# Layer 1's memory K/V projection, moved into the pairs of chunk attention: 18 matmuls in each pair, in two groups

## The edit

Layer 1's K/V projection of the memory (192 matmuls) leaves its place behind the output projection. 48 of its matmuls now stand among the first two pairs' scores, and 18 in each of the eight pairs: six behind the first turned block, twelve ahead of the last scores. Two PSUM banks, 6 and 7 at first and then 6 alone, hold its sums, so the turned blocks have two banks instead of three until the last two pairs. GpSimd splits the memory and six of the eight weight pieces; ScalarE copies the sums out, and the keys' norms are taken after chunk attention. Pieces of the output projection are now loaded behind those of the K/V projection. Scores are made in parts between the turned blocks, copies alternate between ScalarE and VectorE, and some buffers are laid out anew so that layer 1's keys and values keep until cross-attention.

The core of the diff:

```diff
-        SERIES = {"norm": ("n0", "m", "x0", "f0", "c", "x1", "f1"), "back": ("mo", "kv0", "xq0", "xo0", "d0", "ca", "co", "kv1", "xq1", "xo1", "d1")}
+        SERIES = {"norm": ("n0", "m", "x0", "f0", "c", "x1", "f1"), "back": ("mo", "kv0", "xq0", "xo0", "d0", "ca", "kv1", "co", "xq1", "xo1", "d1")}
...
         PIECE0 = len(panels)
         for i in range(2):
             add_pieces(f"abo{i}", A["ab_w_out"], 512 * i)
+        add_kv(0)
         add_xa_ffn(0)
         for i in range(6):
             add_pieces(f"ca{i}", A["c_w_qkv"], 512 * i)
+        add_kv(1)
         for i in range(2):
             add_pieces(f"cao{i}", A["c_w_out"], 512 * i)
         add_xa_ffn(1)
...
-        def mem_split_act(a):
-            a.wait_ge(sem("mem_kept"), after("mem_kept", 1))
-            a.wait_ge(sem("c_o"), CH // 2)
-            a.activation(mem_T1[0], memT, ACT.Copy).then_inc(sem("mem_hi"), 1)
-
-        def mem_split_dve(v):
-            v.wait_ge(sem("mem_hi"), 1)
-            v.tensor_tensor(mem_T1[1], memT, mem_T1[0].bitcast(F32), ALU.subtract).then_inc(sem("mem_lo"), 1)
+        def mem_split_pool(g):
+
+            g.wait_ge(sem("mem_kept"), after("mem_kept", 1))
+            g.wait_ge(sem("ca_turned"), 8)
+            g.wait_ge(sem("c_mask"), after("c_mask", 4))
+            link(g, g.tensor_copy(mem_T1[0], memT), "mem_hi")
+            g.tensor_tensor(mem_T1[1], memT, mem_T1[0].bitcast(F32), ALU.subtract).then_inc(sem("mem_lo"), 1)
+            g.wait_ge(sem("mem_lo"), 1)
...
+        def kv1_pe(pe, j, i, kh, ks=range(4)):
+
+            n = MT * j + i
+            if kh == 0 and ks[0] == 0:
+                if n == 0:
+                    pe.wait_ge(sem("mem_lo"), 1)
+                if n >= 2:
+                    kv1_copied(pe, n - 1)
+            w = take_split(pe, f"kv1{j}_{kh}", 4)
+            for k in ks:
+                kk = 4 * kh + k
+                ins = product(pe, ps[:, KV1_BANK[n], :], of(mem_T1, kk, slice(i * P, (i + 1) * P)), of(w, k), kk == 0, kk == KT - 1)
+            if ks[-1] == 3:
+                if i == MT - 1:
+                    ins.then_inc(panel_used, 1)
+                elif kh == 1:
+                    ins.then_inc(sem("kv1_mm"), 1)
+
+        def kv1_part_pe(pe, f):
+
+            n, q = MT + f // 4, f % 4
+            kv1_pe(pe, n // MT, n % MT, q // 2, range(2 * (q % 2), 2 * (q % 2) + 2))
+
+        def kv1_ended_act(a, f):
+
+            if f % 4 == 3:
+                kv1_copy_act(a, MT + f // 4)
...
+        def kv1_copy_act(a, n):
+
+            j, i = n // MT, n % MT
+            kv_wait(a, 1, j, i)
+            if j < 2:
+                a.activation(xk_rows[1][:, i, j * 512:(j + 1) * 512], ps[:, KV1_BANK[n], :], ACT.Copy).then_inc(sem("kv1_raw"), 1)
+            else:
+                a.activation(xv[1][:, i, (j - 2) * 512:(j - 1) * 512], ps[:, KV1_BANK[n], :], ACT.Copy).then_inc(sem("kv1_v"), 1)
...
+        def kv1_norms_act(a):
+
+            a.wait_ge(sem("kv1_raw"), 4)
+            sqrt_table(a)
+            for n in range(8):
+                i, h = n // XH, n % XH
+                if n >= 4:
+                    a.wait_ge(sem("kv1_sq"), after("kv1_sq", n - 3))
+                a.activation(k1_junk[:, (n % 4) * 256:(n % 4 + 1) * 256], xk_rows[1][:, i, h * XD:(h + 1) * XD], ACT.Square,
+                             accum_out=kss[:, i, h:h + 1]).then_inc(sem("kv1_sq"), 1)
+            a.wait_ge(sem("kv1_sq"), after("kv1_sq", 8))
+            a.activation(kr, kss, ACT.Sqrt, bias=pcol("eps"), scale=1.0 / XD).then_inc(sem("kv1_rt"), 1)
...
-        def ca_scores_pe(pe, m):
-            if m == 0:
-                pe.wait_ge(sem("c_Ta"), 8)
-                pe.wait_ge(sem("c_Tv"), 8)
-            else:
-                pe.wait_ge(sem("c_s2"), 8 * m)
-            for n, i in enumerate(CA_ROWS):
+        def ca_scores_pe(pe, m, part):
+            if part[0] == 0:
+                if m == 0:
+                    pe.wait_ge(sem("c_Ta"), 8)
+                    pe.wait_ge(sem("c_Tv"), 8)
+                else:
+                    pe.wait_ge(sem("c_s2"), 8 * m)
+            for n in part:
+                i = CA_ROWS[n]
                 if n == 3:
...
+        def p_bank(g):
+            return 4 + g % 2 if g < 48 else (4, 5, 0, 1, 2, 3)[(g - 48) % 6]
+
+        def ca_turn_p_pe(pe, m, blocks):
+            for n in blocks:
                 s, e = n // 2, n % 2
                 g = 8 * m + n
-                if g >= 3:
-                    pe.wait_ge(sem(COPY[(g - 3) % 8][0]), 4 * ((g - 3) // 8) + COPY[(g - 3) % 8][1])
+                if 50 <= g < 54:
+                    pe.wait_ge(sem("c_s2"), 4 * CH)
+                elif g >= 2:
+                    before = g - 6 if g >= 54 else g - 2
+                    pe.wait_ge(sem(COPY[before % 8][0]), 4 * (before // 8) + COPY[before % 8][1])
                 for i in range(s, TT):
                     if s == 0:
                         pe.wait_ge(sem(RESCALE[i][0]), after(RESCALE[i][0], RESCALE[i][1] * (2 * m + e) + RESCALE[i][2]))
-                    ins = pe.transpose(ps[:, 4 + g % 3, i * P:(i + 1) * P], p_c(m, e, i)[:, s * P:(s + 1) * P], ident)
+                    ins = pe.transpose(ps[:, p_bank(g), i * P:(i + 1) * P], p_c(m, e, i)[:, s * P:(s + 1) * P], ident)
                 ins.then_inc(sem("c_tr"), 1)
...
-            ca_scores_pe(pe, 0)
-            ca_scores_pe(pe, 1)
+            for m in range(MT):
+                ca_scores_pe(pe, m, (0, 1, 2))
+                kv1_pe(pe, 0, m, 0, range(0, 2))
+                ca_scores_pe(pe, m, (3,))
+                kv1_pe(pe, 0, m, 0, range(2, 4))
+            for i in range(MT):
+                kv1_pe(pe, 0, i, 1)
             for m in range(CH // 2):
-                ca_turn_p_pe(pe, m)
-                if m + 2 < CH // 2:
-                    ca_scores_pe(pe, m + 2)
+                more = m + 2 < CH // 2
+                ca_turn_p_pe(pe, m, (0,))
+                kv1_part_pe(pe, 3 * m)
+                ca_turn_p_pe(pe, m, (1, 2, 3, 4))
+                if more:
+                    ca_scores_pe(pe, m + 2, (0,))
+                ca_turn_p_pe(pe, m, (5, 6))
+                if more:
+                    ca_scores_pe(pe, m + 2, (1, 2))
+                ca_turn_p_pe(pe, m, (7,))
+                kv1_part_pe(pe, 3 * m + 1)
+                kv1_part_pe(pe, 3 * m + 2)
+                if more:
+                    ca_scores_pe(pe, m + 2, (3,))
                 ca_values_pe(pe, m)
...
+            split["a"] = upto("kv13_1")
+            kv1_copy_act(a, 0)
+            kv1_copy_act(a, 1)
             for m in range(CH // 2):
+                def exps(e, js):
+                    if m + 1 < CH // 2:
+                        for j in js:
+                            exp(m + 1, e, CA_EXP[j])
+
                 if m + 1 < CH // 2:
                     a.wait_ge(sem("c_max"), m + 2)
-                for e in range(2):
-                    for j in range(4):
-                        if m + 1 < CH // 2:
-                            exp(m + 1, e, CA_EXP[j])
-                        n = 4 * e + j
-                        if COPY[n][0] == "c_pa":
-                            ca_copy(a, m, n)
+                exps(0, (0, 1))
+                ca_copy(a, m, 0)
+                exps(0, (2, 3))
+                kv1_ended_act(a, 3 * m)
+                ca_copy(a, m, 2)
+                exps(1, (0, 1))
+                ca_copy(a, m, 4)
+                exps(1, (2, 3))
+                ca_copy(a, m, 6)
+                if m + 1 == CH // 2:
+                    pieces_hi(a, "cao0_0")
+                kv1_ended_act(a, 3 * m + 1)
+                kv1_ended_act(a, 3 * m + 2)
                 a.wait_ge(sem("c_o"), m + 1)
...
             sums(0)
+            pieces_lo(v, "kv10_1")
             sums(1)
             rescale(0, 0)
             rescale(0, 1)
+            split["v"] = upto("kv13_1")
             for m in range(CH // 2):
                 if m > 0:
                     out_lo(m - 1)
-                for n in range(8):
-                    if COPY[n][0] == "c_pv":
-                        ca_copy(v, m, n)
-                    if n == 4 and m + 1 < CH // 2:
-                        rescale(m + 1, 0)
+                ca_copy(v, m, 1)
+                if m + 1 < CH // 2:
+                    rescale(m + 1, 0)
+                ca_copy(v, m, 3)
+                ca_copy(v, m, 5)
                 if m + 2 < CH // 2:
-                    sums(m + 2)
+                    sums(m + 2, rest=False)
+                ca_copy(v, m, 7)
+                if m + 2 < CH // 2:
+                    sums(m + 2, first=False)
                 if m + 1 < CH // 2:
                     rescale(m + 1, 1)
+            v.wait_ge(sem("w_lo"), nth(where["kv13_1"]) + 1)
+            pieces_lo(v, "cao0_0")
             out_lo(CH // 2 - 1)
+            pieces_lo(v, "cao0_1")
...
+            def piece(name, masked):
+                n = where[name]
+                g.wait_ge(sem("c_mask"), after("c_mask", 2 * masked))
```

(125 more changed lines are left out.)

58 lines of the change are left out of this document (31 added, 27 removed).

## The computation

```python
mem_n = rms_norm(mem, mem_norm_g)
...
        x = x + chunk_attention(rms_norm(x, c_norm_g[i]), c_w_qkv[i], c_w_out[i],
                                c_q_norm_g[i], c_k_norm_g[i], c_rel_bias[i])
    x = x + memory_cross_attention(rms_norm(x, xa_norm_g[layer]), mem_n, xa_w_q[layer],
                                   xa_w_kv[layer], xa_w_out[layer],
                                   xa_q_norm_g[layer], xa_k_norm_g[layer])
    x = x + swiglu(rms_norm(x, f_norm_g[layer]), f_w_gate[layer], f_w_up[layer], f_w_down[layer])
...
def memory_cross_attention(h, mem_n, w_q, w_kv, w_out, q_g, k_g):
    q = rms_norm((h @ w_q).reshape(bsz, seq, XA_HEADS, XA_HEAD_DIM), q_g)
    kv = (mem_n @ w_kv).reshape(bsz, n_mem, 2, XA_HEADS, XA_HEAD_DIM)
    k = rms_norm(kv[:, :, 0], k_g)
    v = kv[:, :, 1]
```

## Baseline

| what | value |
|---|---|
| time, median of 3 runs | 1730.71 us (1730.12 to 1730.98) |
| profiled execution: its own time | 1731.64 us |
| profiled execution: span | 1729.8 us |
| TensorE busy | 1652.7 us (96%) |
| TensorE weight loads busy | 1349.1 us (78%) |
| VectorE busy | 776.0 us (45%) |
| ScalarE busy | 622.8 us (36%) |
| GpSimd busy | 228.4 us (13%) |
| mean granted TensorE clock | 0.987 |

### Its profile

One profiled execution on the slowest core, in us unless ns is written; L12 is line 12 of the kernel. 1 busy time (PEld: TensorE's weight loads), 2 busy tenths in 40 slices (PEclk: granted clock), 3 DMA queues, 4 the chain that ended last, 5 costly groups with the idle time before them and its releaser, 6 DMA issues.

```text
span 1729.8 us, 22605 instructions
## 1 busy us (share of the span) xinstructions
PE 1652.7 (96%) x9358; PEld 1349.1 (78%) x9358; DVE 776.0 (45%) x1011; ACT 622.8 (36%) x1006; POOL 228.4 (13%) x305
## 2 busy tenths in 40 slices
PE   5989989999999999999999997899999999999999
PEld 4778788777878788888888885478786878888887
DVE  4668335544444444442235437944354444444222
ACT  6542333344433322221124336634353432222110
POOL 3863034010000211110000000000000011111000
PEclk9999899999999999999999998999999999999999
DMA  6610112134212333332222231213411233333221
GB/s 205 128 49 14 60 52 75 38 111 144 74 49 74 97 97 97 97 97 97 98 97 87 94 112 37 86 42 132 143 49 49 73 100 96 96 97 97 97 98 73
DMA packets 146802, 151.85 MB, mean 88 GB/s; under 512 B 8865, under 2 KB 109345, under 8 KB 146593
## 3 DMA queue, kind: packets, MB, share of 16 engines
q1 hardware_dynamic: 146720, 150.69, 28.0%
HBM read 147.53 MB, written 3.15 MB: 87 GB/s over the span
## 4 chain that ended last, share of the span: by engine, by line
PE 87%; DVE 7%; ACT 3%; issue 2%; DMA 0%; SPq 0%; POOL 0%; DVEq 0%; ACTq 0%
PE ps L325 24%; PE ps L327 24%; PE ps L326 24%; PE ps L1640 1%; PE ps L2000 1%; DVE sb L602 1%; PE ps L1617 1%; PE ps L956 1%; DVE w_lo_ab L297 1%; DVE sb L2070 1%; PE ps L1234 1%; ACT sb L1651 1%; PE ps L417 1%; ACT sb L2042 1%; PE ps L1245 1%
## 5 line engine op out<-in xcount | busy, mean ns | idle before, releaser
L325 PE MATMUL ps<-h_hi,w_hi 128*128 128x512 f32 x864 | 338.5, 392 | 4.4 <-DVE w_lo L1814 3.9
L326 PE MATMUL ps<-h_lo,w_hi 128*128 128x512 f32 x864 | 337.3, 390 | 0.0
L297 DVE TENSOR_TENSOR w_lo<-raw,w_hi 128x2048 fp32r<-128x2048 f32 x70 | 160.4, 2292 | 385.9 <-ACT w_hi L293 385.9
L293 ACT ACTIVATE w_hi<-raw 128x2048 fp32r<-128x2048 f32 x84 | 160.7, 1915 | 430.7 <-PE ps L327 430.2
L327 PE MATMUL ps<-h_hi,w_lo 128*128 128x512 f32 x704 | 274.6, 390 | 0.0
L325 PEld LDWEIGHTS ps<-h_hi,w_hi 128*128 128x128 f32 x864 | 163.0, 189 | 39.0 <-issue 4.7
L326 PEld LDWEIGHTS ps<-h_lo,w_hi 128*128 128x128 f32 x864 | 162.9, 188 | 33.8
L1814 DVE TENSOR_TENSOR w_lo<-raw,w_hi 128x2048 fp32r<-128x2048 f32 x44 | 138.1, 3138 | 53.5 <-ACT w_hi L1796 53.5
L327 PEld LDWEIGHTS ps<-h_hi,w_lo 128*128 128x128 f32 x704 | 132.5, 188 | 27.8
L1796 ACT ACTIVATE w_hi<-raw 128x2048 fp32r<-128x2048 f32 x44 | 84.3, 1916 | 161.2 <-PE ps L327 161.2
L325 PE MATMUL ps<-w_hi,a_hi 128*128 128x512 f32 x352 | 137.3, 390 | 1.7 <-DVE up L1812 1.7
(11 more groups left out here) (370 smaller groups left out, 2673.0 us busy)
## 6 DMA issues: line engine op xcount, KB each, us to landing
raw<-in_f_w_gate SPq DMA_DIRECT2D x44, 512.0 KB, 3.9
raw<-in_f_w_up SPq DMA_DIRECT2D x44, 512.0 KB, 5.1
raw<-in_f_w_down SPq DMA_DIRECT2D x44, 512.0 KB, 4.1
raw<-in_xa_w_kv SPq DMA_DIRECT2D x16, 1024.0 KB, 5.0
raw<-in_c_w_qkv SPq DMA_DIRECT2D x12, 1024.0 KB, 5.0
raw<-in_ab_w_in SPq DMA_DIRECT2D x10, 1024.0 KB, 5.8
raw<-in_xa_w_q SPq DMA_DIRECT2D x8, 1024.0 KB, 4.9
raw<-in_xa_w_out SPq DMA_DIRECT2D x8, 1024.0 KB, 4.9
```

Source lines behind the costliest of these rows:

```text
L293: a.activation(w_hi[:, n % 2, :], raw[n % 2], ACT.Copy).then_inc(sem("w_hi"), 1)
L297: v.tensor_tensor(w_lo(n)[:, n % 2, :], raw[n % 2], w_hi[:, n % 2, :].bitcast(F32), ALU.subtract).then_inc(sem("w_lo"), 1)
L325: pe.matmul(out, a[0], b[0], start=start, stop=False)
L326: pe.matmul(out, a[0], b[1], start=False, stop=False)
```

## Expected

Chunk attention, not bound by TensorE before, would become TensorE-limited (11.3 us a pair against 9.0). Saving 43.5 us and paying 27 (4 + 19 + 1 + 3) nets about 16.5 us: 1714 us, between 1703 and 1725.

## On the chip

The kernel needs nearly the same time, 0.48% more.

| | before | after |
|---|---|---|
| time, median | 1730.41 us (1729.41 to 1730.98, 6 runs) | 1737.98 us (1736.27 to 1741.78, 6 runs) |
| profiled execution: its own time, span | 1731.64, 1729.8 us | 1737.2, 1735.4 us |
| VectorE busy | 776.0 us | 787.7 us |
| GpSimd busy | 228.4 us | 273.4 us |
| mean granted TensorE clock | 0.987 | 0.988 |

The ratio is 1.0048, with a 95% interval of 1.0036 to 1.0060: half a per cent slower, where 1 per cent faster had been forecast.

What follows compares the result with a forecast made beforehand.

Steps and rivals of the forecast that it cites:

- GpSimd's split of the pieces: Chunk attention: splitting six weight pieces and the memory might slow VectorE, giving 15 us a pair, about 1735 us; slower 0.07.
- TensorE becoming the limit: Chunk attention pairs: TensorE's 7.2 us of own work plus 4.1 us of added matmuls makes 11.3, above 9.0 before.
- The pairs with scores: Chunk attention's six pairs with scores: 12 us each, against about 9.0 before, since two turn banks leave some waits.
- The last two pairs: End of chunk attention: 9.5 us each after the change, against about 9.0 before.
- The stretch ahead of the pairs: Before the pairs, where TensorE mostly waits: 48 matmuls of 10.9 us add an estimated 4 us.
- What came back: Behind the output projection: layer 1's K/V projection, 192 matmuls, leaves its serial place, freeing 43.5 us before added costs.
- a later first output panel: Output projection: its first panel comes later, costing 1 us.
- an exposed turn of the query rows: After the output projection: layer 1's query rows follow with no projection in between, costing 3 us.

## Review

### Why the prediction was wrong

The prediction was 1714 us, by moving 43.5 us of matmuls out of a serial place and paying 27 us for them: 4 ahead of the pairs, 19 in the pairs, 1 before the output projection and 3 before layer 1's query projection. The measured time is 1737.98 us, 7.6 us above the 1730.41 of before.

**The main cause: VectorE stood still while GpSimd split weight pieces.** The change gave GpSimd six pieces of 128x2048, each a cast of 1.89 us and a subtract of 4.56 us, in the middle of chunk attention. While one runs, two kinds of VectorE's instructions that read and write SBUF alone, the rescaling of the softmax rows and the negated maximum, do not proceed: four rescalings of 1.27 us lasted 7.13 us, and a maximum of 128x8 elements lasted 4.00 us in place of 0.17. The two kinds took 27.4 us more in all, and TensorE waited 13.3 us for rescaled rows, up to 8.0 us at once, and only 1.2 us for a piece that GpSimd had not finished. With GpSimd's work on those pieces cut from 2048 columns to 4, and all else as in the change, the kernel took 1716.45 us, 21.5 us less: the change would have been faster than before without it (ratio 0.992, 0.990 to 0.9939).

**The step that failed.** The prediction's sum put GpSimd's split of the pieces at nothing. It named the split as its strongest way to be wrong, but priced it by the wrong rule: it took a subtract on VectorE that lasts 3.14 us in the feed-forward stage and 2.29 us elsewhere, stretched a pair by 3.14/2.29, added late pieces to reach 15 us a pair and 1735 us, and gave a slower outcome 0.07. A factor is the wrong form. The price is an addition: VectorE's instruction waits until GpSimd's ends, so the price goes by what is left of GpSimd's instruction, and a 0.17 us instruction pays as much as a long one. The feed-forward row itself is such an addition, as the trace of before shows: there VectorE's subtract meets a GpSimd subtract of 1.29 us, and its extra 0.83 to 1.12 us are what was left of that one less about 0.14 us, 43 times of 44. In chunk attention the maximum that started 3.98 us before the end of GpSimd's subtract took 3.83 us more than its 0.17. Read so, GpSimd's subtracts of 4.56 us would have spoken for several us each. The Trainium skill bears this out (page "VectorE: DVE Perf Modes", sections "Mode 2×_2P — use both read ports for one tensor" and "Why PSUM operands drop a tier"; the lock itself on "SBUF — State Buffer", section "SBUF: two separate sides"): a `tensor_scalar` from SBUF to SBUF, float32 too, reads its one tensor through both of VectorE's read ports, while one with a PSUM operand cannot. The trace agrees on both sides: the rescalings and the maximum, both `tensor_scalar`, were held, and a score sum, which reads PSUM, took 0.42 us inside a GpSimd subtract, as before the change.

**TensorE becoming the limit: right in part, and the pairs were dearer.** With GpSimd's work on the pieces cut, first to eighth values grew by 24.6 us (61.15 to 85.72) where the forecast had 19 for the pairs, and TensorE was busy for 9.1 to 9.9 of every 10 us from 1070 to 1140. The pairs with scores took 12.9 to 13.9 us against the 12 of the forecast. The pair of before had been put at 9.0 us by counting records; the distance of two pairs' values was 9.67, so these pairs grew by 3.6 us each where 3 were forecast. The last two pairs had been put at 9.0 us before and 9.5 after; they took 6.3 and 6.5 before, and 10.8 and 8.8 with the pieces cut, so they grew by 6.8 us together where 1 was forecast. But TensorE's own matmuls are not the whole of it: with 15 of the 18 left out of each pair as well, first to eighth values still took 77.7 us, 16.6 more than before, and the pairs with scores 11.2 to 14.2, with TensorE waiting 9.7 us for ScalarE's copies of the turned blocks. So the new order of the parts and the two turn banks have a price of their own, which no run splits between them.

**The stretch ahead of the pairs: right in size.** With GpSimd's pieces cut it grew by 5.0 us (22.94 to 27.90), with 4 forecast. With the pieces whole, it grew by 11.35 us. Some of that agreement is luck: the granted clock there was 0.78 and 0.53 before the change (1050 to 1060 and 1060 to 1070 us) and 1.00 with the 48 matmuls in the waits, and the forecast had not counted on the clock.

**What came back: right, and slightly better.** The stretch from the output projection to the query projection fell by 43.2 us. The 1 us for a later first output panel did not appear (3.80 and 3.79 us), and of the 3 us for an exposed turn of the query rows only 0.3 did, by difference from 43.5.

With GpSimd's pieces cut the terms sum to 5.0 + 24.6 - 43.2, or -13.6 us, and the run showed -14.2 (1716.45 against 1730.63). That is near the forecast's -16.5 because the dearer pairs and the 3.7 us saved on the last two terms partly cancel. The term that was missing is the hold, 21.5 us.

**Not the matmuls.** With 15 of the 18 matmuls taken out of each pair and GpSimd's pieces whole, the kernel took 1727.34 us: of 27.2 us of matmuls only 10.6 came back. With GpSimd's pieces cut as well it took 1705.78 us, so the matmuls cost 10.7 us there, and the pieces cost 21.6 us with few matmuls and 21.5 us with all. So neither price depends on the other as far as the runs can tell, and that of the pieces is twice that of the matmuls. With the pieces split by ScalarE and VectorE, and everything computed, it took 1730.11 us: VectorE was no longer held, but TensorE waited 9.5 us for low parts that came late in VectorE's order.

### What to carry to other kernels

An idle engine is not a free one. Before moving elementwise work to GpSimd, list VectorE's instructions of that stage that touch SBUF alone, and count for each meeting what is left of GpSimd's instruction, whatever the size of VectorE's; the trace tells which of them are held. When a row shows the same instruction at two durations, look in the timeline for what it overlaps, and settle whether the difference is a factor or an addition before scaling it to another stage.

### What the runs showed of the hardware

In chunk attention only VectorE lost: GpSimd's six subtracts of weights took 4.50 to 4.63 us, and its subtract of the memory, beside which nothing on VectorE was held, 4.54, while VectorE paid up to 4.84 us for an instruction of 0.49. But the hold works both ways. In the feed-forward stage of the kernel before, a GpSimd subtract that started together with VectorE's 2.29 us subtract (566.57 us) took 3.43 us in place of 1.29. Nor is all of VectorE's SBUF work held: a reciprocal of 128x4 elements took its usual 0.17 us inside a GpSimd subtract (1063.33 us). In chunk attention VectorE's total loss was nearly the same, about 27 us, with all the matmuls and with 3 of 18, though the meetings fell at other places: less at the rescalings (35.9 us against 40.7) and more at the maximum (13.1 against 8.5).

The waiting had a second price. TensorE waited 7.96 us in one piece, until 1154.05 us. The granted clock was 0.51 from 1150 to 1160 us, and there the first four score records of a pair (1157.18 us) took 2.08 us where they took 1.13 us (1135.30) in an undisturbed pair; with GpSimd's pieces cut it stayed at 1.00 throughout the pairs. What the lower clock cost in all was not separated from the hold.
